# A further order of the steps of a hybrid SSD and gMLP layer, run on eight cores

## The chip, the cores and the metric

The kernel runs on the 8 cores of one Trainium2 chip, each with its own part of the batch and no exchange between them. The time is that of the slowest core, in microseconds (us) of the device. The times given are of single executions and their median; the profile is of one more execution, recorded on its slowest core.

## The reference, cut to what matters

One layer with two branches that read the same normalised input, for 4 prompts of 8192 rows and 32 short samples of 32 rows:

```
h = rms_norm(x, g_pre) * (1 + scale) + shift
z, xbc, dt_raw, u, v, gt = split(h @ w_in)
xbc = silu(causal_conv(xbc, width 4));   xs, B, C = split(xbc)
dt = softplus(dt_raw + dt_bias);         a = -exp(a_log)
y = ssd_scan(xs, dt, a, B, C, state) + d_skip * xs
ssd_out  = y * silu(z)
gmlp_out = silu(gt) * u * (W_s @ layer_norm(v) + b_s)
mix = concat(ssd_out, gmlp_out) @ w_out
out = x + gate * rms_norm(mix, g_post)
```

The outputs are `out` for prompts and samples, the last rows before the convolution, the last scan states, and the normalised v of the samples.

## The kernel before, in words

**Tiling.** A core has one half of a prompt, 4096 rows, in 16 super-blocks of 256 rows (n = 16), and 128 rows of samples as a last one. Part 1 scans the first half of the prompt (stream F), which gives the state and the convolution's last rows at the start of the core's own half, and beside it computes the gMLP branch of the core's own rows (stream M). Its results go to scratch in memory (`ht_scr`, `gc_scr`). Part 2 reads them back, computes the SSD branch of the core's rows, and the output projection.

**What sets the order.** The function `make_plan` writes one list of steps. Each of the five engine programs (`pe_prog`, `act_prog`, `dve_prog`, `pool_prog`, `sp_prog`) walks the whole list and issues, for each step, only that engine's share. So an engine keeps the order of the list in its own instructions, and the engines are tied to each other by semaphores alone: to move a step past one that no common engine works on changes nothing. Two steps that take turns at the same PSUM buffer (`psG` has two banks, which the steps take in turn; `psX`, `psQ` and `psO` are single) wait for each other through `g_free`, `taps`, `q_free` and `o_free`.

**The steps**, with the lines of the profile. A step is written as (name, super-block, tile), and the list adds it with `add(condition, name, ...)`.

- `xb`, `xa`, `tp`, `sl`: the convolution of two blocks of 128 channels. `xb` is 32 matmuls of 128x259 (L959) into `psX`; `xa` is the last tap with bias, two ScalarE operations psX to acc (L1259); `tp` are the three other taps, six VectorE operations (L1488); `sl` is the SiLU of acc into bufA or BC, on ScalarE (L1281). The next `xb` needs the last taps of the one before it.
- `g`, `ge`, `u`, `ue`: gate and u of the gMLP branch. 16 matmuls (L923) twice over per step; `ge` is a SiLU on ScalarE (L1335), `ue` a product on VectorE (L1533).
- `v`, `vs`, `vn`: v (L982), its statistics on VectorE, its normalisation on ScalarE (L1357) and the product with the weights on GpSimd (L831). For the samples' block `vn` also holds two VectorE products (L1558, L1561) that wait for loads into xin. `mx` and `me`: the spatial product and its use (L1080, L1568).
- `dt`, `dq`, `dp`, `cu`, `ce`: the step widths. `dt` is 32 small matmuls (L996); `dp` on ScalarE is Exp and Ln (L1287, L1289), then two VectorE operations (L1598, L1601); `cu` are small fp32 matmuls (L1008 to L1020); `ce` is Exp on ScalarE (L1301, L1304), then a VectorE product.
- `sq`, `rv`, `xs`, `tr`, `ev`: a super-block's norm and transposition.
- `tf`, `tb`, `bt`, `xd`, `hd`, `ms`, `hu`: the scan's state in part 1, `hu` being a VectorE sum H + psQ (L1510).
- Part 2, twice per super-block (a half iteration of 128 rows): `sg` (L1120) makes the exponents of the decay, `ew` is their Exp on ScalarE (L1388), in two parts of two operations, `em` the product with mCBT on GpSimd (L860), `hu` on ScalarE is the copy of H into Hbf (L1379), `z`/`ze` the gate z and its SiLU on ScalarE (L923, L1346), `ym`/`ye` the output of the scan (L1130 to L1139, L1688), `o` the output projection (L1155), `oe` its norm: Square on ScalarE (L1396), a small step on VectorE (L1696), a power on GpSimd (L875), a product on VectorE (L1700) and the sum with the residual on GpSimd (L878). `hc` on GpSimd copies the convolution's three rows. `shd` are four products on GpSimd (L866), once.

ScalarE's functions come in tables. A load of a table (ACT_TABLE_LOAD) isn't written in the kernel: it is put ahead of a function that the table in place doesn't hold, and the profile gives it the line of that function.

**Where the order is set.** `part1(k)` is called for k = 0 to 17; for k = 2 to 15 both streams are in full work. `last_of_part1` is the last call of part 1, written out by hand. `part2(i)` for i = 1 to 16 calls `half` twice; `conv(t, ...)` inside it adds the convolution of the next super-block, which for i = 1 is there in the second half only, and for i = 16 not at all. `tail` follows.

Of the kernel before, what the change touches and what calls it, by code (L numbers as in the profile page):

```python
# [39 lines left out]
def make_plan(n):  # L40
# [8 lines left out]
    def f_ok(s):  # L49
        return 0 <= s < n  # L50
# [4 lines left out]
    def add(ok, *step):  # L55
        if ok:
            plan.append(step)

    def part1(k):
# [23 lines left out]
        add(scan, "xd", fp, 0)
        add(ct(0), "xa", g, ct(0, 1))
        add(mp1, "mx", m - 1, 1)
        add(ml, "ge", m, 0)
# [6 lines left out]
        add(scan, "tb", fp)  # L93
        add(scan, "bt", fp)
# [75 lines left out]
    def last_of_part1():  # L170
# [3 lines left out]
        def seq(*steps):  # L174
# [28 lines left out]
    def part2(i):  # L203
# [17 lines left out]
        def half(j, c, t):  # L221
# [1584 lines left out]
```

## Time and profile before

| | |
|---|---|
| median of 3 executions | 1582.01 us (1580.62 to 1751.29) |
| the profiled execution | 1582.45 us |
| its span, from first to last instruction of the slowest core | 1580.8 us |
| spans of the 8 cores | 1569.7 to 1580.8 us |
| busy in the span: TensorE | 1426.9 us (90%) |
| VectorE | 1017.2 us (64%) |
| ScalarE | 861.0 us (54%) |
| GpSimd | 630.9 us (40%) |
| TensorE's mean granted clock, slowest core | 0.954 |

The 1.65 us between the span and the time of that execution lie outside the program's instructions. Part 1 fills the time up to about 840 us, part 2 the rest. TensorE is the busiest engine; its weight loads run beside its matmuls and are counted apart.

### The profile page before, as it was taken

The numbers are of one execution on the slowest core, as the hardware profiler recorded it, in microseconds if no ns is written. First come the engines' busy times: TensorE is split into PE (matmuls) and PEld (weight loads), VectorE is DVE, ScalarE is ACT, GpSimd is POOL, SyncE is SP. The second block draws the span as 40 slices with busy tenths as digits, with TensorE's granted clock in tenths as the row PEclk, the third lists the DMA queues.
The fourth block names the chain that finished last, engine by engine and source line by source line (L and its number), as shares of the span: only waits on it lengthen the run. The fifth ranks groups of instructions, "written<-read, shape, count | busy, mean of one in ns | idle before, by whom it ended". The sixth has DMA issues, their size and how long they took to land.

```text
span 1580.8 us, 34423 instructions; the slowest of 8 cores (1569.7 to 1580.8 us)
## 1 busy us (share of the span) xinstructions
PE 1426.9 (90%) x11958; PEld 1006.6 (64%) x11958; DVE 1017.2 (64%) x2076; ACT 861.0 (54%) x1489; POOL 630.9 (40%) x478
## 2 busy tenths in 40 slices
PE   5677999999999999998877999999999999999775
PEld 2455767777777777776664666666666666666532
DVE  0256757777777777775644666776766667767532
ACT  1245546666656556654533666566666665666531
POOL 0201212222222222222214566666666666666363
PEclk9668999999999999999987999999999999999887
DMA  8995112333343122212225122112221122222012
GB/s 248 195 183 170 67 62 80 101 103 107 108 108 93 71 80 81 81 54 68 67 68 141 68 81 81 67 69 81 81 80 54 69 81 81 81 81 74 28 63 107
DMA packets 75735, 144.82 MB, mean 92 GB/s; under 512 B 9613, under 2 KB 46487, under 8 KB 75567
## 3 DMA queue, kind: packets, MB, share of 16 engines
q1 hardware_dynamic: 55599, 104.31, 19.6%
q0 software_dynamic: 19968, 38.31, 11.1%
q8 instruction: 101, 1.65, 0.4%
q14 instruction: 67, 0.55, 0.1%
HBM read 121.02 MB, written 38.39 MB: 101 GB/s over the span
## 4 chain that ended last, share of the span: by engine, by line
PE 62%; DVE 14%; issue 8%; ACT 7%; POOL 5%; DMA 3%; SPq 0%; DVEq 0%; ACTq 0%; POOLq 0%
PE psX L959 15%; PE psO L1155 15%; PE psG L923 12%; DVE acc L1488 6%; PE psO L982 5%; POOL EW L860 3%; DVE tmpo L1700 3%; ACT EW L1388 2%; DMA wx<-w_in 2%; PE psG L1028 2%; PE psG L1120 2%; ACT L1287 1%; POOL small L875 1%; ACT acc L1259 1%; DVE xs L1419 1%
## 5 line engine op out<-in xcount | busy, mean ns | idle before, releaser
L1488 DVE SCALAR_TENSOR_TENSOR acc<-psX,smallc,acc 128x256 f32<-128x256 f32 (+1 forms) x1092 | 443.4, 472 | 79.9 <-ACT acc L1259 79.9
L959 PE MATMUL psX<-hT,wx 128*128 128x259 bf16 (+1 forms) x2912 | 371.3, 283 | 54.6 <-DVE acc L1488 47.7
L959 PEld LDWEIGHTS psX<-hT,wx 128*128 128x128 bf16 x2912 | 285.1, 101 | 128.6 <-issue 66.8
L1259 ACT ACTIVATE acc<-psX,smallc 128x256 f32<-128x256 f32 (+1 forms) x364 | 198.6, 558 | 221.5 <-PE psX L959 219.9
L860 POOL TENSOR_TENSOR EW<-EW,mCBT 128x1024 bf16<-128x1024 bf16 x66 | 139.6, 2126 | 205.4 <-ACT EW L1388 205.4
L755 POOL TENSOR_TENSOR small<-small,smallc 128x2 f32<-128x2 f32 (+1 forms) x33 | 23.0, 697 | 346.4 <-DVE small L1429 346.4
L923 PE MATMUL psG<-hM,wu 128*128 128x256 bf16 (+1 forms) x1088 | 126.7, 270 | 11.2 <-ACT sgt L1335 6.4
L923 PE MATMUL psG<-hM,wg 128*128 128x256 bf16 (+1 forms) x1088 | 127.2, 271 | 9.7 <-DVE bufC L1533 7.7
L1155 PE MATMUL psO<-wout,gC 128*128 128x512 bf16 x528 | 130.5, 392 | 4.2 <-DVE tmpo L1700 4.2
L923 PE MATMUL psG<-hT,wz 128*128 128x256 bf16 (+1 forms) x1088 | 128.3, 272 | 1.4 <-ACT bufB L1346 1.1
L1281 ACT ACTIVATE bufA<-acc 128x512 bf16<-128x512 f32 (+1 forms) x132 | 81.9, 621 | 84.0 <-DVE acc L1488 83.5
L831 POOL TENSOR_TENSOR vhat<-vhat,gvBb 128x1024 bf16<-128x1024 bf16 x33 | 70.6, 2140 | 140.5 <-ACT vhat L1357 140.5
L1155 PE MATMUL psO<-wout,bufB 128*128 128x512 bf16 x528 | 126.5, 384 | 0.0
L849 POOL TENSOR_TENSOR M<-DA,cmB 128x1024 bf16<-128x1024 f32 x66 | 124.0, 1903 | 0.7
L923 PEld LDWEIGHTS psG<-hM,wu 128*128 128x128 bf16 x1088 | 101.4, 98 | 31.5 <-issue 16.2
L982 PE MATMUL psO<-wv,hM 128*128 128x512 bf16 x528 | 119.3, 379 | 0.0
L923 PEld LDWEIGHTS psG<-hM,wg 128*128 128x128 bf16 x1088 | 102.6, 98 | 21.5 <-issue 10.3
L923 PEld LDWEIGHTS psG<-hT,wz 128*128 128x128 bf16 x1088 | 101.8, 98 | 18.0 <-issue 3.3
L878 POOL TENSOR_TENSOR res<-res,tmpo 128x1024 f32<-128x1024 f32 x33 | 77.6, 2353 | 50.6 <-DVE tmpo L1700 50.6
L1155 PEld LDWEIGHTS psO<-wout,gC 128*128 128x128 bf16 x528 | 51.5, 101 | 56.5 <-issue 11.3
L1155 PEld LDWEIGHTS psO<-wout,bufB 128*128 128x128 bf16 x528 | 50.9, 99 | 56.8 <-issue 3.2
L982 PEld LDWEIGHTS psO<-wv,hM 128*128 128x128 bf16 x528 | 50.4, 98 | 54.6
(183 smaller groups left out, 2255.0 us busy)
## 6 DMA issues: line engine op xcount, KB each, us to landing
xin<-xp SPq DMA_DIRECT2D x32, 512.0 KB, 4.4
xin<-xc SPq DMA_DIRECT2D x32, 512.0 KB, 4.3
res<-xc SPq DMA_DIRECT2D x32, 512.0 KB, 4.5
yc<-res POOLq DMA_DIRECT2D x32, 512.0 KB, 3.9
ada<-w_ada SPq DMA_DIRECT2D x8, 1024.0 KB, 10.4
ht_scr<-hM SPq DMA_DIRECT2D x16, 512.0 KB, 2.8
gc_scr<-bufC SPq DMA_DIRECT2D x16, 512.0 KB, 2.7
hT<-ht_scr SPq DMA_DIRECT2D x16, 512.0 KB, 4.0
```

The source lines that it names most:

```text
L831: e.tensor_tensor(out=vhat[j][:], in0=vhat[j][:], in1=gvB[:], op=ALU.mult).then_inc(vg_full, 1)
L849: e.tensor_tensor(out=M2[:, hh * 8:(hh + 1) * 8, :], in0=DA[:, 16 * ch + 8 * hh:16 * ch + 8 * hh + 8][:, :, None].to_broadcast([128, 8, 128]),
L860: e.tensor_tensor(out=EW[:, hh * 8:(hh + 1) * 8, :], in0=EW[:, hh * 8:(hh + 1) * 8, :], in1=mCBT[:, hh:hh + 1, :].to_broadcast([128, 8, 12 ...
L878: e.tensor_tensor(out=res[m % 2][:], in0=res[m % 2][:], in1=tmpo[:], op=ALU.add).then_inc(res_sum, 1)
L923: r = e.matmul(psG[slot][:, c * TS:(c + 1) * TS], lhsT=w_[:, kc, (2 * t + c) * 128:(2 * t + c + 1) * 128], rhs=h[:, kc, c0:c0 + TS], start ...
L959: r = e.matmul(dst, lhsT=wx[:, kc, (2 * t + c) * 128:(2 * t + c + 1) * 128], rhs=hT[g % 2][:, kc, 4:132] if g == 2 * n else hT[g % 2][:, k ...
L982: r = e.matmul(psO[:, cbk * 512:(cbk + 1) * 512], lhsT=hM[s % 2][:, kc, j * 128:(j + 1) * 128], rhs=wv[:, kc, cbk * 512:(cbk + 1) * 512], ...
L1155: r = e.matmul(psO[:, cbk * 512:(cbk + 1) * 512], lhsT=src[:, kc % 8, j * 128:(j + 1) * 128], rhs=wout[:, kc, cbk * 512:(cbk + 1) * 512], ...
L1259: e.activation(out=dst, in_=src, func=AF.Identity, scale=cw[:, i, 3:4], bias=cb[:, i:i + 1]).then_inc(acc_full, 1)
L1281: e.activation(out=dst, in_=acc[m % 2][:, :, 0:W], func=AF.Silu).then_inc(conv_out, 1)
L1488: op = e.scalar_tensor_tensor(out=dst, in0=src, scalar=cw[:, i, k:k + 1], in1=dst, op0=ALU.mult, op1=ALU.add)
L1700: e.scalar_tensor_tensor(out=tmpo[:], in0=psO[:], scalar=small[:, 26:27], in1=GG[v][:], op0=ALU.mult, op1=ALU.mult).then_inc(o_free, 1)
```

## The change

The change is in `make_plan` alone: the same 2779 steps, in another order, in `part1`, in `last_of_part1` and in `half` of part 2. What each step issues, its waits, buffers and semaphores are as before. Cut to what the prediction speaks of:

```diff
@@ part1(k) @@
         add(ml, "v", m, 0)
         add(ct(0), "sl", g, ct(0, 1))
+        add(ct(1), "xa", g, ct(1, 1))
         add(ml, "u", m, 0)
         add(ml, "vs", m, 0)
         add(ml, "ue", m, 0)
-        add(ct(1), "xa", g, ct(1, 1))
+        add(conv or ml, "dt", k)
+        add(conv or ml, "dq", k)
         add(scan, "ms", fp)
         add(ml, "vn", m, 0)
         add(ct(1), "xb", g, ct(1, 1))
-        add(scan, "hu", fp)
         add(f_ok(fn), "xs", "F", fn)
-        add(conv or ml, "dt", k)
-        add(conv or ml, "dq", k)
         add(ml, "g", m, 1)
-        add(ml, "ge", m, 1)
         add(ct(1), "tp", g, ct(1, 1))
         add(conv or ml, "dp", k)
-        add(k == GATE_AT(n), "gt", 0)
+        add(ml, "ge", m, 1)
         add(ct(2), "xb", g, ct(2, 1))
+        add(scan, "hu", fp)
         add(conv or ml, "cu", k)
         add(ct(2), "xa", g, ct(2, 1))
+        add(ct(1), "sl", g, ct(1, 1))
         add(conv or ml, "ce", k)
...
         add(ml, "g", m, 3)
+        add(ct(4), "sl", g, ct(4, 1))
+        add(ml, "mx", m, 0)
         add(mn, "tr", "M", m + 1, 1)
+        add(ml, "u", m, 3)
         add(mn, "ev", "M", m + 1, 1)
         add(ml, "ue", m, 3)
         add(ml, "me", m, 0)
-        add(ml, "u", m, 3)
-        add(ct(4), "sl", g, ct(4, 1))
-        add(ml, "mx", m, 0)
@@ last_of_part1 @@
...
+            ("ge", s, 0), ("z", 0, 0), ("u", s, 0), ("ze", 0, 0), ("tp", n + 1, 0), ("ue", s, 0),
+            ("xb", n + 1, 1), ("g", s, 1), ("vn", s, 0), ("ue", s, 1), ("sl", n + 1, 0), ("xa", n + 1, 1),
...
@@ part2(i), half @@
+            add(i == n and j == 0, "shd")
+            add(s_, "ew", a, j, 0)
+            add(s_, "em", a, j, 0)
             add(s_, "sg", a, j, 0)
-            add(s_, "ew", a, j, 0)
-            add(i == n and j == 0, "shd")
-            add(s_, "zs", a, j)
+            conv(p + 1, "sl")
             add(o_, "o", c, t, 3)
-            add(s_, "ms", a, j)
-            add(s_, "sg", a, j, 1)
             add(s_, "ew", a, j, 1)
             add(s_, "em", a, j, 1)
...
+            add(s_, "ym", a, j, 0)
             add(zv and j == 0, "gl", i)
-            add(s_, "ym", a, j, 0)
+
+            add(s_, "ym", a, j, 1)
+            conv(p + 2, "sl")
+            add(s_, "ye", a, j, 1)
             for z_ in zs_[1:]:
                 add(zv and z_ is not None, "z", i, z_)
                 add(zv and z_ is not None, "ze", i, z_)
-
-            add(s_, "ye", a, j, 1)
-            add(s_, "ym", a, j, 1)
-            conv(p + 2, "sl")
```

**On ScalarE in part 1.** A stretch of a steady iteration of `part1`. `vhat` is `vn`, `dtw` is `dp`, `sgt` is `ge`, `acc` is `xa`, `exF` and `EX` are `ce`, `hT` is `ev`, `bufA` is `sl`, `xs` is `sq`. Before:

```order
L1357 ACTIVATE vhat<-psO,small 128x1024
L1335 ACTIVATE sgt<-psG 128x512
L1287 ACTIVATE dtw<-dtw 128x64
L1289 ACTIVATE dtw<-dtw 128x64
L1259 ACTIVATE acc<-psX,smallc 128x256 x2
L1301 ACTIVATE exF<-psG 128x64
L1304 ACTIVATE EX<-psG 128x3x32
L1236 ACTIVATE hT<-psG,modfm,gm 128x256 x4
L1281 ACTIVATE bufA<-acc 128x512
L1209 ACTIVATE xs,small<-xin 128x1024 x2
L1281 ACTIVATE bufA<-acc 128x512
```

And now:

```order
L1357 ACTIVATE vhat<-psO,small 128x1024
L1287 ACTIVATE dtw<-dtw 128x64
L1289 ACTIVATE dtw<-dtw 128x64
L1335 ACTIVATE sgt<-psG 128x512
L1259 ACTIVATE acc<-psX,smallc 128x256 x2
L1281 ACTIVATE bufA<-acc 128x512
L1301 ACTIVATE exF<-psG 128x64
L1304 ACTIVATE EX<-psG 128x3x32
L1236 ACTIVATE hT<-psG,modfm,gm 128x256 x4
L1209 ACTIVATE xs,small<-xin 128x1024 x2
L1281 ACTIVATE bufA<-acc 128x512
```

The Exp and Ln of `dp` now stand ahead of the SiLU of `ge`, and one SiLU of `sl` stands ahead of the Exp of `ce`.

**On ScalarE in part 2.** One half iteration. `EW` is `ew`, `Hbf` is `hu`, `tmpo` is `oe`, `BC` is `sl` (in the next half `bufA`), `bufB` is `ze`, `Btm` is `bt`. Before:

```order
L1259 ACTIVATE acc<-psX,smallc 128x256 x2
L1388 ACTIVATE EW<-psG 128x512 x4
L1379 CAST Hbf<-H 128x1024
L1396 ACTIVATE tmpo,small<-psO 128x1024
L1281 ACTIVATE BC<-acc 128x512
L1259 ACTIVATE acc<-psX,smallc 128x256 x2
L1346 ACTIVATE bufB<-psG 128x512 x2
L1281 ACTIVATE BC<-acc 128x512
L1325 COPY Btm<-psG 128x256
```

And now:

```order
L1259 ACTIVATE acc<-psX,smallc 128x256 x2
L1388 ACTIVATE EW<-psG 128x512 x2
L1281 ACTIVATE BC<-acc 128x512
L1388 ACTIVATE EW<-psG 128x512 x2
L1379 CAST Hbf<-H 128x1024
L1396 ACTIVATE tmpo,small<-psO 128x1024
L1259 ACTIVATE acc<-psX,smallc 128x256 x2
L1346 ACTIVATE bufB<-psG 128x512
L1281 ACTIVATE BC<-acc 128x512
L1346 ACTIVATE bufB<-psG 128x512
L1325 COPY Btm<-psG 128x256
```

A SiLU now stands between the two pairs of Exp, and the last `sl` of the half stands between the two `ze`.

**On VectorE at the end of part 1.** The samples' block. `xin` are the two products of `vn` that wait for loads, `acc` is `tp`, `bufC` is `ue`. The difference:

```order
 L1568 TENSOR_TENSOR bufC<-psQ,bufC 128x8x128
 L1616 TENSOR_TENSOR EX<-EX,dtw 128x16
+L1488 SCALAR_TENSOR_TENSOR acc<-psX,smallc,acc 128x256 x6
+L1533 TENSOR_TENSOR bufC<-psG,sgt 128x2x128
 L1553 SCALAR_TENSOR_TENSOR small<-small 128x1
 L1558 TENSOR_TENSOR xin<-xin 128x1024
 L1561 TENSOR_TENSOR xin<-xin 128x1024
-L1533 TENSOR_TENSOR bufC<-psG,sgt 128x2x128
-L1488 SCALAR_TENSOR_TENSOR acc<-psX,smallc,acc 128x256 x6
```

The taps of one `tp` and one `ue` now stand ahead of the two products that wait.

## Rows read from the trace of the kernel before

**Rows 1.** Windows, part 2 and part 1: length, busy PE, PEld, DVE, ACT, POOL; clock, DMA

```profile
883.96:926.13 42.17, 41.48 (x347) 28.32 (x345) 29.81 (x55) 26.24 (x43) 26.78 (x17) 1.00 0.22 76
...
349.16:390.08 40.92, 38.51 (x361) 29.64 (x359) 30.53 (x69) 24.73 (x45) 10.78 (x11) 1.00 0.38 104
```

**Rows 2.** Chain that ended last, in a half of part 2: start, us, what

```profile
1072.39 1.28 DVE tmpo L1700
1073.67 1.97 DVE acc L1488 x5
...
1075.78 1.96 PE psX L959 x16
```

**Rows 3.** Timeline of ScalarE in the same half: start, us, instruction, idle before

```profile
1066.27 1.09 ACT L1388 ACTIVATE EW<-psG 128x512 bf16<-128x512 f32 x2
1067.58 1.08 ACT L1388 ACTIVATE EW<-psG 128x512 bf16<-128x512 f32 x2 [0.23 <-PE psG L1120]
1068.74 1.05 ACT L1379 CAST Hbf<-H 128x1024 bf16<-128x1024 f32 x1
...
1070.61 0.19 ACT L1396 ACTIVATION_READ_ACCUMULATOR tmpo<-psO 128x1 f32 x1
1070.82 1.28 ACT L1281 ACT_TABLE_LOAD   x1
1072.11 0.63 ACT L1281 ACTIVATE bufA<-acc 128x512 bf16<-128x512 f32 x1
1072.65 1.00 ACT L1259 ACTIVATE acc<-psX,smallc 128x256 f32<-128x256 f32 x2
```

**Rows 4.** Timeline of GpSimd in the same half

```profile
1067.55 4.22 POOL L860 TENSOR_TENSOR EW<-EW,mCBT 128x1024 bf16<-128x1024 bf16 x2 [5.44 <-ACT EW L1388]
```

**Rows 5.** Timeline of VectorE in the tail

```profile
1555.62 0.14 DVE L1696 TENSOR_SCALAR small<-small 128x1 f32<-128x1 f32 x1
1556.57 1.29 DVE L1700 SCALAR_TENSOR_TENSOR tmpo<-psO,small,GG 128x1024 f32<-128x1024 f32 x1 [0.81 <-POOL small L875]
```

**Rows 6.** Timeline of TensorE in the same half of part 2

```profile
1069.51 1.91 PE L923 MATMUL psG<-hT,wz 128*128 128x256 bf16 x16
```

**Rows 7.** Groups of ScalarE: count, busy us, mean ns, idle before

```profile
L1281 ACT ACT_TABLE_LOAD x47 | 60.3, 1283 | 0.9
L1388 ACT ACT_TABLE_LOAD x32 | 41.1, 1283 | 69.6 <-PE psG L1120 69.6
L1287 ACT ACT_TABLE_LOAD x19 | 24.4, 1283 | 4.2 <-DVE dtw L1585 3.9
```

**Rows 8.** Timeline of ScalarE in an iteration of part 1

```profile
370.44 1.20 ACT L1357 ACTIVATE vhat<-psO,small 128x1024 bf16<-128x1024 f32 x1
372.53 0.60 ACT L1335 ACTIVATE sgt<-psG 128x512 bf16<-128x512 f32 x1 [0.90 <-PE psG L923]
...
374.44 0.26 ACT L1287 ACTIVATE dtw<-dtw 128x64 f32<-128x64 f32 x1
```

**Rows 9.** Timeline of TensorE in the same iteration: matmuls that waited

```profile
353.54 1.91 PE L923 MATMUL psG<-hM,wu 128*128 128x256 bf16 x16 [0.39 <-ACT sgt L1335]
...
377.82 1.91 PE L923 MATMUL psG<-hM,wu 128*128 128x256 bf16 x16 [0.26 <-ACT EX L1304]
```

**Rows 10.** Timeline of TensorE in the first iteration

```profile
70.44 0.57 PE L996 MATMUL psG<-wx,hT 128*128 128x16 bf16 x16 [2.90 <-DMA wx<-w_in]
73.70 3.62 PE L959 MATMUL psX<-hT,wx 128*128 128x259 bf16 x16 [2.69 <-DVE acc L1488]
```

**Rows 11.** Timeline of TensorE: two long waits around the end of part 1

```profile
728.47 3.37 PE L959 MATMUL psX<-hT,wx 128*128 128x259 bf16 x16 [4.64 <-DMA hT<-ht_scr]
...
817.39 1.86 PE L923 MATMUL psG<-hM,wg 128*128 128x128 bf16 x16 [6.90 <-DVE bufC L1533]
```

**Rows 12.** Timeline of GpSimd in the last iteration of part 2

```profile
1509.02 7.47 POOL L866 TENSOR_TENSOR SH<-SH,totS 128x1024 f32<-128x1024 f32 x4
```

**Rows 13.** Timeline of TensorE in the last iteration of part 2

```profile
1518.71 0.64 PE L1139 MATMUL psQ<-EW,LX 128*64 128x128 bf16 x8 [4.35 <-POOL EW L860]
```

More of the change, by code:

```diff
@@ L79, in part1 @@
         mp1 = 0 <= m - 1 < n
+        add(ct(0), "xa", g, ct(0, 1))
+        add(ml, "ge", m, 0)
         add(scan, "tf", fp, 0)
         add(ct(0), "xb", g, ct(0, 1))
+        add(mp1, "mx", m - 1, 1)
+        add(scan, "xd", fp, 0)
         add(scan, "hd", fp)
[L83 to L86, printed above, removed]
         add(scan, "xd", fp, 1)
-        add(ct(0), "tp", g, ct(0, 1))
-        add(mp1, "me", m - 1, 1)
         add(scan, "tf", fp, 1)
@@ L93, in part1 @@
         add(scan, "tb", fp)
+        add(ct(0), "tp", g, ct(0, 1))
+        add(mp1, "me", m - 1, 1)
         add(scan, "bt", fp)
@@ L144, in part1 @@
         add(k < 2, "ws", k, 2)
+        add(ct(3), "tp", g, ct(3, 1))
+        add(ml, "ue", m, 2)
         add(ct(4), "xb", g, ct(4, 1))
@@ new lines, in last_of_part1 @@
+        seq(("g", m, 0), ("hc", n + 1), ("wss",), ("me", m - 1, 1), ("ge", m, 0), ("mx", m - 1, 1),
+            ("sq", "M", s), ("v", m, 0), ("hl", 1), ("rv", "M", s), ("u", m, 0), ("vs", m, 0), ("ue", m, 0),
+            ("xs", "M", s), ("dt", k), ("g", m, 1), ("vn", m, 0), ("dq", k), ("dp", k), ("ge", m, 1),
+            ("u", m, 1), ("ue", m, 1), ("cu", k), ("ce", k), ("tr", "M", s, 0), ("ev", "M", s, 0), ("ge", m, 2),
+            ("v", m, 1), ("tr", "M", s, 1), ("ev", "M", s, 1), ("g", m, 2), ("vs", m, 1), ("u", m, 2),
+            ("ue", m, 2), ("mx", m, 0), ("dt", k + 1), ("dq", k + 1), ("g", m, 3), ("vn", m, 1), ("ge", m, 3),
+            ("ue", m, 3), ("dp", k + 1), ("u", m, 3), ("me", m, 0), ("v", s, 0), ("mx", m, 1), ("vs", s, 0),
+            ("me", m, 1), ("cu", k + 1), ("xb", n + 1, 0), ("xa", n + 1, 0), ("ce", k + 1), ("g", s, 0),
+            ("ge", s, 0), ("z", 0, 0), ("u", s, 0), ("ze", 0, 0), ("tp", n + 1, 0), ("ue", s, 0),
+            ("xb", n + 1, 1), ("g", s, 1), ("vn", s, 0), ("ue", s, 1), ("sl", n + 1, 0), ("xa", n + 1, 1),
+            ("u", s, 1), ("z", 0, 1), ("ge", s, 1), ("tp", n + 1, 1), ("ue", s, 2), ("sl", n + 1, 1),
+            ("ze", 0, 1), ("tp", n + 1, 2), ("ge", s, 2), ("g", s, 2), ("xb", n + 1, 2), ("xa", n + 1, 2),
+            ("mx", s, 0), ("u", s, 2), ("g", s, 3), ("ge", s, 3), ("z", 0, 2), ("ze", 0, 2), ("u", s, 3),
+            ("ue", s, 3), ("ze", 0, 3), ("me", s, 0), ("z", 0, 3), ("sl", n + 1, 2))
@@ L234, in half @@
             add(s_, "tx", a, j)
-            conv(p, "sl")
             add(o_, "o", c, t, 1)
             sconv(*((2, 3) if j == 0 else ()))
-            add(s_, "em", a, j, 0)
             add(s_, "mc", a, j)
-            add(j == 1 and i < n, "hc", n + i + 1)
+            conv(p, "sl")
             conv(p + 1, "xb", "xa")
@@ L243, in half @@
             add(o_, "o", c, t, 2)
-            conv(p + 1, "tp")
             sconv(*((4, 5) if j == 0 else ()))
             add(i == n and j == 0, "sl", 2 * n, 5)
+            conv(p + 1, "tp")
             add(s_, "mz", a, j)
+            add(i == n and j == 0, "shd")
+            add(s_, "ew", a, j, 0)
+            add(s_, "em", a, j, 0)
             add(s_, "sg", a, j, 0)
-            add(s_, "ew", a, j, 0)
-            add(i == n and j == 0, "shd")
-            add(s_, "zs", a, j)
+            conv(p + 1, "sl")
             add(o_, "o", c, t, 3)
-            add(s_, "ms", a, j)
-            add(s_, "sg", a, j, 1)
             add(s_, "ew", a, j, 1)
             add(s_, "em", a, j, 1)
+            add(s_, "zs", a, j)
+            add(s_, "ms", a, j)
+            add(j == 1 and i < n, "hc", n + i + 1)
+            add(s_, "sg", a, j, 1)
             add(s_, "hu", a, j)
             add(o_, "oe", c, t)
+            conv(p + 2, "xb", "xa")
             nxt = (a, 1) if (j == 0 and a < n) else (a + 1, 0)
+            add(i == 1 and j == 0, "gg")
             add(s_ and a < n, "m2", *nxt)
-            conv(p + 1, "sl")
-            add(i == 1 and j == 0, "gg")
             conv(p + 2, "tp")
```

29 lines of the change are left out of this document (6 added, 23 removed).

## The prediction

> **What bounds the kernel now.** I read the granted clock and spans of the cores first, then windows of steady iterations, then the chain that ended last inside them, then the timeline of each engine over one iteration. The windows come out the same one after another: 42.17 us for an iteration of part 2 with TensorE busy for 41.48, and 40.92 us in part 1 with TensorE busy for 38.51, at full clock [rows 1]. So TensorE sets the pace, and all of its idle time is 0.7 us per iteration of part 2 and 2.4 us per iteration of part 1. A better order can't give more than 15 x 0.7 + 14 x 2.4 = 44 us there. What it can lose has no such limit, and the chain shows where. Through half of part 2 it doesn't stay on TensorE. It leaves it at the exponents `sg`, and goes by ScalarE's Exp and GpSimd's product to the norm of the output: tmpo at 1072.39, five taps at 1073.67, and only then the next `xb` at 1075.78 [rows 2]. This loop over four engines is as long as TensorE's own work. Any microsecond put on ScalarE between `sg` and `oe` lengthens the half.
>
> **The change, step by step.** Most moves change nothing: they move a step past steps of other engines. What is left are the changes within one engine.
>
> *ScalarE's tables.* Exp and SiLU don't share a table here: the trace has a load of 1283 ns at the first Exp after a SiLU and at the first SiLU after an Exp [rows 7]. The three groups shown hold 98 loads, and four small ones the other 6, so 104. I counted the turns from Exp or Ln to SiLU and back in ScalarE's order of before: 104 too, so the count can be trusted for the new order. There it is 198. Of the 94 more, 58 are in part 2, 2 in each of 29 halves, and 36 in part 1 and at its end. All together they are 94 x 1.283 = 121 us of ScalarE, which is busy for 861 us of 1581 and has room for them. So the sum isn't 121 us; what counts is which of them lie on a path.
>
> *Part 2, the first term.* Before, the four Exp of a half stand together. Now a SiLU (`sl`) stands between the two pairs. In time: the first pair ends at 1067.36 [rows 3]. Then come a load 1.28, the SiLU 0.63 and a load back 1.28 [rows 3], so the second pair begins at about 1070.6 in place of 1067.58, 3.0 us later. Behind it on ScalarE are queued the copy to Hbf and the Square of `oe`, whose end moves from 1070.80 [rows 3] to 1073.8. VectorE's small step, GpSimd's power and tmpo follow. Where GpSimd is free, tmpo begins 0.95 us after the small step's begin [rows 5]: so at 1073.9 + 0.95 = 1074.85. Before, it was at 1072.39 [rows 2], because GpSimd was still in its two products of 4.22 us until 1071.77 [rows 4]; that gave 0.5 us of cover. In the new order the second product begins when the second pair ends, at 1071.7, and takes 2.1 us, so it ends with the small step and isn't later. tmpo is 2.5 us later, and the five taps and the next `xb` with it. The removed load (the one ahead of `sl` behind `oe`) goes to `ze` and delays no one: the `xa` ahead of the taps needs no table and is done by 1074.9. Each half grows by 2.5 us: 29 halves (i = 1 has the convolution in its second half only, i = 2 to 15 in both) x 2.5 = 72.5 us. From below, the least is what TensorE's own wait gives: the first `z`, at 1069.51 [rows 6], takes the psG bank that the second pair has to free, at 1070.6 + 0.6 + 0.1 = 1071.3, so 1.8 us, and 29 x 1.8 = 52. From above it is the whole 3.0 us, 87.
>
> The other moves there cost nothing. `ym` hh = 1 ahead of the second `z`: its EW is ready at 1073.9, and TensorE, held up by the bank, comes to it at about 1075. The last `sl` ahead of the second `ze`: it waits for the taps and holds up that `ze`, the copy to Btm and the next `xa`, about 0.5 us of slack that the path over tmpo leaves at `xb`. `hc` behind `em` on GpSimd is 0.2 us, and its reader is the next super-block.
>
> *Part 1, steady, k = 2 to 15.* Now `dp` (Exp, Ln) stands ahead of `ge`, and an `sl` ahead of `ce`. Behind vhat, which ends at 371.64 [rows 8], ScalarE has to do: load, Exp, Ln, load, `ge`, two `xa`, `sl`, load, two Exp of `ce`. That is 3 x 1.28 + 4 x 0.26 + 0.60 + 1.00 + 0.63 = 7.1 us [rows 3, 8], without a gap, since the work of the others is there in time: to 378.75. TensorE's `u` needs the bank that the last Exp frees. It began at 377.82 [rows 9], and will at 378.9: 1.1 us later. The 0.39 us before the last `u` [rows 9] go, because `mx` now fills them, but `dt` ahead of `ms` and `xb` gives that back. 14 x 1.1 = 15 us. Below it is -5 (all cover, and 14 x 0.39 won), above 35 (2.5 us each, a `u` that waits with a halved clock behind it).
>
> *The first two iterations.* In k = 0, `dt` now stands ahead of the second `xb` on TensorE. It waits for the third part of wx until 70.44 [rows 10]. Before, that `xb` was done by then, and the next began at 73.70 with its taps out of the way. Now it begins at 71.0, takes 3.6 us at the low clock like the one at 73.70 [rows 10], and a tap chain of 2.4 us follows, so the next is at 77.2: 3.5 us. Two loads before `ce`, whose product stands ahead of the next taps on VectorE, give some 2 us in each of k = 0 and 1. Together 8 us; from 3 to 10.
>
> *End of part 1.* VectorE stood in the samples' `vn` waiting for two loads while its `ue` and taps were queued behind it, and TensorE idled 6.90 us [rows 11]. Those two stand ahead now, so TensorE can go on through an `xb`, `g`, `u` and `z`, about 5.5 us of work, though `vn` itself starts some 2.5 us later. I take -6; from -7 to +3.
>
> *Last iteration.* `shd`, 7.47 us of GpSimd [rows 12], stood between the two `em`, and TensorE waited 4.35 us for the second [rows 13], with tmpo late behind it. It stands ahead of both now, where GpSimd had been idle. -5; from -5.4 to 0.
>
> The later `hu` on VectorE frees psQ some 6 us later, but its next user `mx` comes 20 us after that. `gt`, once, is 14 us of the same work in another place. Sum: 72.5 + 15 + 8 - 6 - 5 = 84.5. Against the profiled execution's own time, 1582.45 us (the median of the runs is 1582.01): 1667 us. All lower ends give +38, 1620; all upper ends +135, 1717.
>
> A rule weighed against the trace: a load leaves no gap around it. The one at 1070.82 runs 1.28 us, the SiLU begins at 1072.11, and the load itself begins 0.02 us after the instruction ahead of it ended [rows 3]. The Trainium skill, "ScalarE: Activation LUTs", section "What ACT_TABLE_LOAD costs", gives the same 1283 ns and adds a drain of about 1380 ns for every switch. By that rule the estimate would be 1.38 us more for each added load on a path; the trace doesn't agree.
>
> **The rivals.**
>
> *The clock falls.* For: after an idle time of 4.64 us, sixteen matmuls took 3.37 us [rows 11] in place of 1.96 [rows 2], and in the new part 1 TensorE will stand for 2.7 us ahead of one `u`. Against: that is shorter. If it fell once per iteration: 14 x 1.41 = 20 more, 1687 us. In the Trainium skill, "TensorE: Matmul & The Clock Gate", section "HAM oscillation — how this bites in real kernels", idle gaps inside a loop bring the slow clock again in each round; by that rule the time would be this one.
>
> *Only the bank wait counts.* If the path over tmpo has slack that I don't see, a half grows by 1.8 us, not 2.5: 1667 - 20 = 1647 us. Against: the chain of before goes over tmpo in every half.
>
> *Each switch costs more than its load*, 2.66 us in all: 58 + 28 + 4 added loads on paths x 1.38 = 124 more, 1791 us. Against: the rows shown.
>
> *The loads don't come onto the path (not slower).* If ScalarE changed tables while it waits for its input, or fewer turns needed a load than I count, the SiLU between the Exp would cost 0.6 us under GpSimd's cover of 0.5. Then remain -6, -5, -5 and +3: 1569 us. It decides if the groups of table loads don't grow from 104, or if the second pair of Exp begins less than 0.5 us later. Against: before the first Exp, ScalarE had been idle, and its load still stands after the wait, with 69.6 us of idle time ahead of the 32 loads [rows 7]; and between the pairs there is no idle time to hide one in.
>
> **How the numbers follow.** Forecast 0.73, with a range of its own of 1645 to 1690. Clock 0.08, bank wait alone 0.11, dearer switch 0.02, loads off the path 0.06. The range of 1632 to 1695 leaves out the last two, and of the first three what their bounds put outside. Two per cent, 32 us, is about what a measurement here can tell from no change: 1569 us is inside it, and the other cases are beyond on the slow side. Faster 0.01, same 0.05, slower 0.94.
>
> **What would show it.** ACT_TABLE_LOAD x198, ScalarE's busy time near 980 us. An iteration of part 2 of 47.2 us and one of part 1 of 42.0. In part 2 a wait of 1.8 us ahead of the first `z`, for ScalarE's EW, and some 1 us ahead of the first `xb` for the taps. In part 1 a wait of over 2 us ahead of `u` for EX. No 6.90 us wait at the samples' `vn`, no 4.35 us in the last iteration, the third `xb` at 77. It is wrong if the count stays near 104, if the half grows by less than 1.8 us, or if the clock in the steady windows leaves 1.00.

## The result and the profile after

The changed kernel takes 1684.57 us (median of 4 executions, 1677.81 to 1712.74), the kernel before beside it 1583.21 us. The ratio is 1.0632, with a 95% interval of 1.056 to 1.0703: slower by 6.3%. The profiled execution took 1679.04 us, its span is 1677.5 us on core 6. In some executions the cores of one die run at a lower clock for a while; the ratios leave those out.

The busy line of the page and the groups of table loads answer to the table and to [rows 7] of before:

```profile
PE 1436.8 (86%) x11814; PEld 1011.0 (60%) x11958; DVE 1021.0 (61%) x2076; ACT 971.1 (58%) x1583; POOL 632.1 (38%) x478
```

```profile
L1388 ACT ACT_TABLE_LOAD x61 | 78.3, 1283 | 66.4 <-PE psG L1120 65.9
L1281 ACT ACT_TABLE_LOAD x49 | 62.9, 1283 | 8.3 <-DVE acc L1488 7.4
L1346 ACT ACT_TABLE_LOAD x31 | 39.8, 1283 | 3.0 <-PE psG L923 2.5
L1287 ACT ACT_TABLE_LOAD x19 | 24.4, 1283 | 0.3
L1335 ACT ACT_TABLE_LOAD x18 | 23.1, 1283 | 2.7 <-PE psG L923 2.1
L1301 ACT ACT_TABLE_LOAD x16 | 20.5, 1283 | 0.3
```

With four loads in three small groups these make 198, against 104. ScalarE is busy for 110 us more, and is still idle 42% of the time. VectorE and GpSimd have the work they had (1021.0 and 632.1 us busy, 1017.2 and 630.9 before).

**Windows.** An iteration of part 2 and one of part 1 (length, busy PE, PEld, DVE, ACT, POOL; clock, DMA share, GB/s), which answer to [rows 1]:

```profile
1139.80:1186.55 46.75, 41.60 (x340) 28.20 (x345) 29.76 (x55) 30.89 (x46) 26.86 (x18) 1.00 0.22 69
391.48:435.58 44.10, 39.76 (x353) 30.53 (x359) 30.80 (x70) 27.08 (x47) 10.78 (x12) 0.96 0.37 96
```

Part 2 went from 42.17 to 46.75 us with the same work on TensorE, so all of it is waiting. Part 1 went from 40.92 to 44.10, and here TensorE's busy time grew too, by 1.25 us, with the granted clock at 0.96: the same matmuls became slower.

**Part 2, a half iteration.** ScalarE's timeline, which answers to [rows 3]:

```profile
1151.32 1.08 ACT L1388 ACTIVATE EW<-psG 128x512 bf16<-128x512 f32 x2
1152.42 1.28 ACT L1281 ACT_TABLE_LOAD   x1
1153.71 0.63 ACT L1281 ACTIVATE BC<-acc 128x512 bf16<-128x512 f32 x1
1154.36 1.28 ACT L1388 ACT_TABLE_LOAD   x1
1155.66 1.09 ACT L1388 ACTIVATE EW<-psG 128x512 bf16<-128x512 f32 x2
```

The chain that ended last, from the second load on (pieces of "issue" left out), which answers to [rows 2]:

```profile
1154.36 1.28 ACT L1388
...
1156.15 0.59 ACT EW L1388
1156.74 0.93 ACT Hbf L1379
1157.67 0.68 ACT tmpo L1396
...
1159.17 0.57 POOL small L875
...
1159.83 1.28 DVE tmpo L1700
1161.12 1.97 DVE acc L1488 x5
```

And what TensorE waits for in that half and the next (start, us, instruction, idle before and what ended it), which answers to [rows 6]:

```profile
1156.40 1.91 PE L923 MATMUL psG<-hT,wz 128*128 128x256 bf16 x16 [1.68 <-ACT EW L1388]
1163.22 1.95 PE L959 MATMUL psX<-hT,wx 128*128 128x259 bf16 x16 [0.82 <-DVE acc L1488]
...
1186.55 1.95 PE L959 MATMUL psX<-hT,wx 128*128 128x259 bf16 x16 [0.74 <-DVE acc L1488]
```

To be seen are the load, SiLU, load between the pairs of Exp, 3.26 us from the end of one pair (1152.40) to the start of the next; the second load, at 1154.36, is also the head of the chain. TensorE meets it twice: 1.68 us at the bank that the second pair frees, and 0.8 us at the taps behind tmpo.

**Part 1, a steady iteration.** ScalarE ahead of the second `u`, which answers to [rows 8], and TensorE's matmuls there, which answer to [rows 9]:

```profile
433.64 1.20 ACT L1357 ACTIVATE vhat<-psO,small 128x1024 bf16<-128x1024 f32 x1
434.86 1.28 ACT L1287 ACT_TABLE_LOAD   x1
...
436.90 1.28 ACT L1335 ACT_TABLE_LOAD   x1
438.20 0.60 ACT L1335 ACTIVATE sgt<-psG 128x512 bf16<-128x512 f32 x1
438.69 1.01 ACT L1259 ACTIVATE acc<-psX,smallc 128x256 f32<-128x256 f32 x2
439.59 0.63 ACT L1281 ACTIVATE bufA<-acc 128x512 bf16<-128x512 f32 x1
440.24 1.28 ACT L1301 ACT_TABLE_LOAD   x1
441.53 0.22 ACT L1301 ACTIVATE exF<-psG 128x64 f32<-128x64 f32 x1
```

```profile
419.16 1.95 PE L959 MATMUL psX<-hT,wx 128*128 128x259 bf16 x16 [0.24 <-POOL hT L780]
435.58 1.96 PE L959 MATMUL psX<-hT,wx 128*128 128x259 bf16 x16 [0.75 <-DVE acc L1488]
442.04 3.30 PE L923 MATMUL psG<-hM,wu 128*128 128x256 bf16 x16 [2.50 <-ACT EX L1304]
```

Now and then the matmuls behind the same wait are not slow, as in this later row of the same trace:

```profile
618.36 1.91 PE L923 MATMUL psG<-hM,wu 128*128 128x256 bf16 x16 [2.50 <-ACT EX L1304]
```

`u` waits 2.50 us in place of 0.26, and its sixteen matmuls then take 3.30 us in place of 1.91. The transposes behind it take 0.92 in place of 0.61. Of the 13 intervals from one `cu` to the next between 162.71 and 743.83, 10 have a granted clock of 0.92 to 0.96, and 3 of 1.00, one of them the interval of the last row above. There is also a wait of 0.24 us, 0.40 in other iterations, for GpSimd's copy of the halo into hT, which before had none.

**Where the time went.** I took the same instructions in both traces as marks: the first `g` with a full clock, the `xb` that waits for hT from memory near the end of part 1 ([rows 11] has the one of before), the product that makes GG at the start of part 2, and the first `xb` of the samples' convolution. The other three marks of before:

```profile
143.22 1.91 PE L923 MATMUL psG<-hM,wg 128*128 128x256 bf16 x16 [0.99 <-DVE XDD L1502]
...
853.39 2.04 PE L1186 MATMUL psO<-tmpo,sel_s 5*128 5x512 f32 x2 [1.25 <-ACT GG L1374]
...
1476.36 1.08 PE L959 MATMUL psX<-hT,wx 128*128 128x128 bf16 x16 [0.48 <-DVE acc L1488]
```

and the four of after:

```profile
147.33 1.91 PE L923 MATMUL psG<-hM,wg 128*128 128x256 bf16 x16 [1.00 <-DVE XDD L1502]
...
770.87 3.62 PE L959 MATMUL psX<-hT,wx 128*128 128x259 bf16 x16 [5.96 <-DMA hT<-ht_scr]
...
893.87 2.04 PE L1186 MATMUL psO<-tmpo,sel_s 5*128 5x512 f32 x2 [1.25 <-ACT GG L1374]
...
1584.14 1.08 PE L959 MATMUL psX<-hT,wx 128*128 128x128 bf16 x16 [0.85 <-DVE acc L1488]
```

| stretch | before | after | difference | forecast |
|---|---|---|---|---|
| start to first `g` | 143.22 | 147.33 | +4.1 | +8 |
| to the `xb` on hT (steady part 1) | 585.25 | 623.54 | +38.3 | +15 |
| to GG (end of part 1) | 124.92 | 123.00 | -1.9 | -6 |
| to the samples' `xb` (part 2) | 622.97 | 690.27 | +67.3 | +72.5 |
| to the end (last iteration) | 104.44 | 93.36 | -11.1 | -5 |
| sum | 1580.8 | 1677.5 | +96.7 | +84.5 |

The sums of before and after are the spans. The two traces are of different cores, 1 and 6. Taken as means over all eight cores of each, the five differences are +1.8, +36.9, -1.7, +67.2 and -6.1 us: the first and the last row hold 2 and 5 us that belong to the two cores and not to the change. The end of part 1 and of part 2 lost their long waits, as the rows of after show: the samples' `g` waits 1.62 us in place of the 6.90 of [rows 11], and the product on EW 0.84 in place of the 4.35 of [rows 13].

```profile
863.80 1.05 PE L923 MATMUL psG<-hM,wg 128*128 128x128 bf16 x16 [1.62 <-DVE bufC L1533]
...
1618.16 0.41 PE L1139 MATMUL psQ<-EW,LX 128*64 128x128 bf16 x8 [0.84 <-POOL EW L860]
```

### The profile page after: what moved, and what is told of

It is laid out like the page before. It is cut to its first block, busy times and chain, and to the rows that moved or that the text cites. A ratio compares the mean times of both kernels' runs of the same rounds, so it can differ in the third digit from the quotient of the medians.

```text
span 1677.5 us, 34373 instructions; the slowest of 8 cores (1669.4 to 1677.5 us)
## 1 busy us (share of the span) xinstructions
PE 1436.8 (86%) x11814; PEld 1011.0 (60%) x11958; DVE 1021.0 (61%) x2076; ACT 971.1 (58%) x1583; POOL 632.1 (38%) x478
## 4 chain that ended last, share of the span: by engine, by line
PE 60%; DVE 12%; ACT 10%; issue 9%; POOL 5%; DMA 3%; SPq 0%; ACTq 0%; DVEq 0%; POOLq 0%
PE psX L959 16%; PE psO L1155 14%; PE psG L923 11%; DVE acc L1488 7%; PE psO L982 5%; DVE tmpo L1700 2%; ACT L1388 2%; PE psG L1120 2%; POOL EW L860 2%; DMA wx<-w_in 2%; PE psG L1028 2%; PE psG L936 2%; ACT EW L1388 1%; ACT L1301 1%; POOL small L875 1%
## 5 line engine op out<-in xcount | busy, mean ns | idle before, releaser
L1259 ACT ACTIVATE acc<-psX,smallc 128x256 f32<-128x256 f32 (+1 forms) x364 | 194.9, 564 | 206.7 <-PE psX L959 206.4
L923 PE MATMUL psG<-hM,wu 128*128 128x256 bf16 (+1 forms) x1088 | 139.6, 286 | 31.2 <-ACT EX L1304 29.8
L923 PEld LDWEIGHTS psG<-hM,wu 128*128 128x128 bf16 x1088 | 107.0, 103 | 54.5 <-issue 34.6
L1155 PE MATMUL psO<-wout,gC 128*128 128x512 bf16 x495 | 122.0, 390 | 5.7 <-DVE tmpo L1700 3.7
L1388 ACT ACT_TABLE_LOAD x61 | 78.3, 1283 | 66.4 <-PE psG L1120 65.9
L1696 DVE TENSOR_SCALAR small<-small 128x1 f32<-128x1 f32 x33 | 5.1, 154 | 163.2 <-ACT tmpo L1396 163.2
```

The costliest lines, as they stand in the source:

```text
L923: r = e.matmul(psG[slot][:, c * TS:(c + 1) * TS], lhsT=w_[:, kc, (2 * t + c) * 128:(2 * t + c + 1) * 128], rhs=h[:, kc, c0:c0 + TS], start ...
L1155: r = e.matmul(psO[:, cbk * 512:(cbk + 1) * 512], lhsT=src[:, kc % 8, j * 128:(j + 1) * 128], rhs=wout[:, kc, cbk * 512:(cbk + 1) * 512], ...
L1259: e.activation(out=dst, in_=src, func=AF.Identity, scale=cw[:, i, 3:4], bias=cb[:, i:i + 1]).then_inc(acc_full, 1)
L1388: e.activation(out=EW[:, 8 * hh + 4 * part_:8 * hh + 4 * part_ + 4, :], in_=psG[slot][:, :].rearrange("p (h l) -> p h l", h=4), func=AF.Ex ...
```

## The experiments

My theory: the added table loads on two paths of ScalarE cost nearly all, in part 2 by the path over tmpo and the bank of psG, in part 1 by the bank that `u` waits for, and there the wait also lets the clock fall. Rivals: another move of the change costs the time (the order on TensorE, VectorE or GpSimd), or the clock in part 1 fell for another reason.

### e1_part1_new and e2_part2_new: the two parts of the change apart

```diff
 e1: part1, last_of_part1 as changed
     half (part 2) as in the kernel before
 e2: part1, last_of_part1 as in the kernel before
     half (part 2) as changed
```

> The changed kernel with half() of part 2 in the old order: only part1 and last_of_part1 are new. From the two traces, between the same instructions, I read +4 us up to the first g, +38 from there to the reload of hT at the end of part 1 (a wait of 2.5 us ahead of u in each iteration, and matmuls at the halved clock behind it), and -2 to the start of part 2. My theory, that these stand by themselves: 1582 + 40 = 1622 us, an iteration of part 1 of 44.1 us, one of part 2 of 42.2 us. Rival, that part 1 pays only what I had forecast (1.1 us per iteration) and the rest comes from elsewhere: about 1600.

> The kernel before with half() of part 2 in the new order. Theory: +67 us over the 29 halves with the convolution (23.4 us in place of 21.1 each), -11 in the last iteration, where shd no longer stands between the two em: 1582 + 56 = 1638 us. Rival, that a part of this belongs to part 1's new order: under 1625.

Measured: e1 1618.05 us, ratio 1.023 (1.0214 to 1.0246). e2 1640.58 us, ratio 1.0371 (1.0353 to 1.039). The product of the two is 1.061, and the whole is 1.0632: the parts add up and don't act on each other. Part 2 gives some 59 us net of its gain in the last iteration, part 1 some 36 us. In e1 the steady window of part 1 is again 0.96 in clock, with the 2.50 us wait ahead of `u`.

### e3_act_order: only ScalarE's order taken back

```diff
@@ part1; in last_of_part1 the first of the two moves @@
-        add(conv or ml, "dp", k)
         add(ml, "ge", m, 1)
+        add(conv or ml, "dp", k)
...
-        add(ct(1), "sl", g, ct(1, 1))
         add(conv or ml, "ce", k)
...
         add(ct(2), "tp", g, ct(2, 1))
+        add(ct(1), "sl", g, ct(1, 1))
@@ half @@
             add(s_, "ew", a, j, 0)
...
-            conv(p + 1, "sl")
             add(o_, "o", c, t, 3)
...
+            conv(p + 1, "sl")
             conv(p + 2, "xb", "xa")
...
-            conv(p + 2, "sl")
             add(s_, "ye", a, j, 1)
...
                 add(zv and z_ is not None, "ze", i, z_)
+            conv(p + 2, "sl")
```

> The changed kernel with ScalarE's order alone put back in three places (ge ahead of dp, sl behind ce, in part 2 both sl behind the Exp pairs and behind the ze), so that it has 104 table loads again; all else of the new order stays. Theory, the table loads are the whole loss: what is left of the change gains, with an iteration of part 1 near 40.2 us, of part 2 near 42.2 us, -11 in the last one: 1563 us. Rival, other engines' new order costs as well (dt ahead of xb, ym ahead of z, hu late): 1600 or more.

Measured: 1571.35 us, ratio 0.9925 (0.9903 to 0.9948). The loads are 104 again, and the whole loss is gone with them. All other moves of the change together make the kernel 0.75% faster than before. I had expected 1563: the steady part 1 gained next to nothing, as its window shows. It is as long as that of [rows 1]:

```profile
377.31:418.22 40.91, 38.52 (x358) 29.56 (x359) 30.70 (x70) 24.63 (x45) 10.77 (x12) 1.00 0.42 103
```

### e6_sl_identity: the SiLU stays between the Exps, but needs no table

```diff
-                    e.activation(out=dst, ..., func=AF.Silu)
+                    fn_ = AF.Identity if g > n + 1 and g < 2 * n and t in (1, 4) else AF.Silu
+                    e.activation(out=dst, ..., func=fn_)
```

This kernel leaves out the SiLU of the blocks of the convolution that stand between the two pairs of Exp, in 28 halves of part 2; an Identity of the same size is in its place.

> The changed kernel in its own order, but the SiLU that stands between the two pairs of Exp in part 2 is an Identity, which needs no table: 28 halves have it (tiles 1 and 4 of the convolution of g = n + 2 to 2n - 1), so SiLU is left out for these. Theory, the loads make the loss and not the place of the sl: 142 loads, a half of 21.1 to 21.6 us in place of 23.4, 28 x 2.1 = 59 us less than the changed kernel, about 1622 us. Rival, the sl itself and the order of ym, z and ze cost a good part: a half over 22.3, over 1650.

Measured: 1614.33 us, ratio 1.0219 (1.0202 to 1.0236), so 70 us less than the changed kernel by the medians and 65 by the ratios. ScalarE's timeline shows Exp, Identity, Exp without a load, and the window of an iteration is 42.18 us long, the 42.17 of before:

```profile
1149.84 0.59 ACT L1389 ACTIVATE EW<-psG 128x512 bf16<-128x512 f32 x1
1150.31 0.63 ACT L1282 ACTIVATE bufA<-acc 128x512 bf16<-128x512 f32 x1
1150.83 1.09 ACT L1389 ACTIVATE EW<-psG 128x512 bf16<-128x512 f32 x2
```

```profile
1116.67:1158.85 42.18, 41.48 (x344) 28.35 (x345) 29.75 (x55) 25.34 (x42) 26.77 (x18) 1.00 0.23 76
```

So the operation between the pairs costs nothing by itself, and the other moves in part 2 together cost nothing in an iteration. The two loads around it cost all of part 2's term. I had expected about 1622, and the gain was larger.

### e4_v_ahead: matmuls of v in the wait of u

The second `v` is put ahead of the second `u`, to fill the 2.50 us with work.

```diff
         add(k < 2, "ws", k, 0)
+        add(full, "v", m, 1)
         add(ml, "u", m, 1)
...
         add(mn, "rv", "M", m + 1)
-        add(full, "v", m, 1)
```

> The changed kernel with the second v of a block (3.45 us of TensorE, ready by then) ahead of the second u, where TensorE waited 2.5 us for ScalarE's Exp; ScalarE's order and its 198 loads stay. Theory, the wait brings the lower clock behind it: both go, 14 x (2.5 + 1.5), an iteration of about 40.5 us at clock 1.00, about 1625 us in all. Rival 1, the wait alone costs, the clock would have fallen anyway: 14 x 2.5, 1644. Rival 2, ScalarE's chain bounds the iteration wherever TensorE waits: no change, 1679.

Measured: 1686.86 us, ratio 1.0669 (1.0649 to 1.0688), no gain at all. New waits came in, and the lower clock moved with them. Two iterations, the first with it and the second without:

```profile
353.26:397.31 44.05, 39.95 (x358) 30.61 (x359) 30.81 (x70) 26.97 (x47) 10.77 (x12) 0.96 0.37 97
413.37:456.80 43.43, 38.40 (x358) 29.68 (x359) 30.04 (x68) 26.73 (x46) 10.77 (x11) 1.00 0.37 98
```

```profile
363.11 2.83 PE L959 MATMUL psX<-hT,wx 128*128 128x259 bf16 x16 [2.46 <-DVE acc L1488]
...
451.37 1.96 PE L959 MATMUL psX<-hT,wx 128*128 128x259 bf16 x16 [2.46 <-DVE acc L1488]
```

With `u` later by a `v`, the `ue` on VectorE is later, and the taps queued behind it are too: the next `xb` waits 2.46 us for them. A step was moved past work that wasn't priced, which is the fault of the experiment and says nothing of the clock's price. Behind the wait of 2.46 us the clock falls as it did behind that of `u`: 10 of 13 intervals from `cu` to `cu` have 0.96 or 0.97 and 3 have 1.00, the same count as in the changed kernel. So the sentence in the next expectation, that this run "had no fall", holds for single iterations and not for the run.

### e5_fill: matmuls without a use in the same wait

Six matmuls of 128x512 on constants, into a bank that the transposes behind them write anyway. They move no step.

```diff
+                    if S == "F" and h == 0 and s >= 3:
+                        for _ in range(6):
+                            e.matmul(psG[slot][:, :], lhsT=wx[:, 0, 0:128], rhs=wx[:, 0, 0:512], ...)
                     for j in range(chunks(S, s)):
                         for kc in range(4):
                             r = e.transpose(
```

> The changed kernel, with six more matmuls of 128x512 (1.3 us) into the bank that the first tr of stream F has just taken, ahead of its transposes, which overwrite them; from s = 3 on. TensorE stands for 2.5 us behind that tr; nobody reads the tr in this time, and u still starts when ScalarE's Exp has ended. So the wait shrinks to 1.2 us and the start of u stays. Theory, the clock falls in the wait and costs by itself: the granted clock of the steady iterations is 1.00 and each is some 1.4 us shorter, about 18 us less than the changed kernel, 1663 us. Rival, the clock's fall costs nothing, since the other engines bound what follows u (the last experiment had no fall and the same time): 1680, whatever the clock does.

Measured: 1662.89 us, ratio 1.0522 (1.0504 to 1.0539): 21.7 us faster than the changed kernel by the medians, 17 by the ratios, with more work in it. The wait ahead of `u` is shorter by the fill and ends where it did, 6.33 us behind the start of the `xb` before it in both traces, and the matmuls behind it are fast again:

```profile
386.45 1.46 PE L936 MATMUL psG<-wx 128*128 128x512 bf16 x6
...
389.55 1.91 PE L923 MATMUL psG<-hM,wu 128*128 128x256 bf16 x16 [1.20 <-ACT EX L1307]
```

```profile
383.22:425.74 42.52, 39.68 (x364) 30.18 (x365) 30.81 (x70) 27.09 (x47) 10.78 (x12) 1.00 0.39 99
```

The window is 42.52 us at a clock of 1.00, against 44.10 at 0.96; all 13 intervals of part 1 have 1.00. So 1.58 us of an iteration is the clock alone, and 42.52 - 40.92 = 1.60 us is waiting.

### e9_sl_back: a shorter wait ahead of u

```diff
-        add(ct(1), "sl", g, ct(1, 1))
         add(conv or ml, "ce", k)
+        add(ct(1), "sl", g, ct(1, 1))
```

> The changed kernel with one step of part 1 put one place later: the SiLU of the second conv tile (bufA, 0.64 us on ScalarE) goes behind the exF and EX evictions for which the second u waits, as it stood in the kernel before; all other turns between SiLU and Exp stay (194 table loads instead of 198). The wait of u should come down from 2.50 to about 1.86 us. Theory A: in steady part 1 it is the length of this wait that lets the granted clock fall (it was 0.96 with 2.50, 1.00 with 1.20 where matmuls filled the rest), and 1.86 us, near the 1.68 that part 2 stands at clock 1.00, is short enough: u takes 1.91 us again, an iteration falls from 44.39 by 0.64 + 1.57 to 42.2 us, the whole by some 31 us, ratio to before about 1.044 (1652 us). Rival B: 1.86 us is still long enough and the clock stays at 0.96: 14 x 0.64 = 9 us, ratio about 1.058 (1675 us). In both cases the 2.50 us wait's length as such is not what costs most, the two differ by the clock alone.

Measured: 1683.35 us, ratio 1.063 (1.0612 to 1.0649), no gain. Theory A fell, and the rival's 9 us of gain didn't come either. An iteration in which both waits cost:

```profile
442.09 2.96 PE L923 MATMUL psG<-hM,wu 128*128 128x256 bf16 x16 [1.99 <-ACT EX L1304]
445.87 1.01 PE L936 MATMUL psG<-cmB,xs 128*128 128x128 bf16 x8 [0.81 <-ACT hT L1236]
446.67 5.07 PE L982 MATMUL psO<-wv,hM 128*128 128x512 bf16 x16
```

`u` waits 1.99 us, half a microsecond less, but the load now stands behind EX and ahead of `ev`, so the transposes wait 0.81 us for the bank that hT frees. The two waits stand close together, and the `v` behind them takes 5.07 us where the kernel before took 3.62. Four of the 13 intervals have a clock of 0.92 or 0.93 and three of 1.00, so the same two waits don't cost the same each time. A table load was moved from one path of TensorE to the next. This is also why I can't say how long a single wait must be for the clock to fall.

### e7_shd_ahead and e8_last_new: the two gains, each in the kernel before

```diff
 e7, in half
+            add(i == n and j == 0, "shd")
             add(s_, "em", a, j, 0)
...
-            add(i == n and j == 0, "shd")
 e8: last_of_part1 as changed, all else as in the kernel before
```

> The kernel before, with the four products of shd ahead of both em of the last iteration on GpSimd, nothing else. Theory, the last iteration's gain of 11 us in the changed kernel is this move: 1582 - 10 = 1572 us. Rival, it is the order of ym ahead of the z there, or another: 1577 or more.

> The kernel before with last_of_part1 in the new order alone (vn of the samples behind the taps; two more table loads). I had forecast -6 us, the traces of the whole change show -2 between the reload of hT and the start of part 2. Theory, the 6.9 us wait at the samples' vn goes, and two to four us come back ahead of cu, where g and dp changed places with a load each: 1578 to 1580. Rival, that wait was the only thing that changed: 1575.

Measured: e7 1573.44 us, ratio 0.9959 (0.9944 to 0.9973). e8 1578.08 us, ratio 0.9986 (0.9977 to 0.9995). The move of `shd` alone is worth 6.5 us. The new end of part 1 is worth 2 us.

### e10_best: e3 with the halo copy in its old place

```diff
@@ part1 of e3_act_order @@
+        add(cv, "hc", g)
         add(scan, "hd", fp)
         add(scan, "xd", fp, 1)
         add(scan, "tf", fp, 1)
-        add(cv, "hc", g)
```

> The changed kernel with ScalarE's order restored (as in the third experiment, 104 table loads, ratio 0.9925) and, in part 1, GpSimd's halo copy (hc) put ahead of the decay of H (hd) again. It should take away the wait of the third xb on GpSimd's hT copy, 0.24 and 0.40 to 0.41 us in turn, in some 14 iterations: 14 x 0.32 = 4.5 us, so 1567 us, ratio 0.9897. Rival: the decay, now later by the 0.21 us copy, or VectorE's taps behind xb, turn up as another wait of the same length, and the ratio stays at 0.9925 (1571).

Measured: 1572.31 us, ratio 0.9931 (0.9914 to 0.9947). This can't be told from e3. In its trace the wait for hT is gone, and over 13 intervals of `cu` it takes 542.7 us against 546.5 in e3, where 4.5 less was expected. Some 1.5 of these 3.8 us aren't the wait: one interval of e3 has a clock of 0.96 and is 42.41 us long, against 40.58 in e10. The profiled execution of e10 began these intervals 4 us later than that of e3 (164.25 and 160.20). The third `xb` was only 0.2 us later (78.58 and 78.37); behind it the same matmuls ran at the lower clock for longer, an `xb` 3.58 us in place of 1.96. In the times no gain shows. Both e3 and e10 beat the kernel before by about 0.7%, and the changed one by 6.7%.

## Why the prediction was right in part 2's mechanism and short in part 1

**The count.** 198 loads were forecast, and there are 198. ScalarE's busy time is 971 us (980 forecast). A load runs 1283 ns, and the next instruction begins 0.01 to 0.02 us after it: 1152.42 to 1153.71, 1154.36 to 1155.66. The rival of a dearer switch, 1791 us, is out; by that rule of the Trainium skill ("ScalarE: Activation LUTs", "What ACT_TABLE_LOAD costs") each of them would have shown 1.38 us more, and the trace doesn't agree.

**Part 2**, 72.5 forecast, 67.3 measured. The path was the one named. The second pair of Exp came 3.26 us after the first, and from its end at 1156.75 to tmpo were 3.08 us (3.17 in the forecast), and from tmpo to `xb` 3.39, as before. The waits of `z` (1.68, forecast 1.8) and `xb` (0.82 and 0.74, forecast about 1) agree. A half grew by 2.29 us, (46.75 - 42.17) / 2, in place of 2.5, and 29 x 2.29 = 66 us. e6 shows that it's the two loads and nothing else. The rival in which only the bank wait counts, 1.8 us each, is out. Most of the missing 0.2 can be read from the rows. The second pair begins 3.03 us later against the first. The cover at GpSimd takes 0.45 of that (0.5 forecast). Another 0.19 goes between the second pair and the small step, 3.32 us before and 3.13 after: the copy to Hbf had begun at 1068.74, behind VectorE's H, which ended at 1068.59, and that wait is gone. The forecast had moved the whole of it along.

**Part 1, steady**, 15 forecast, 38 measured. This is the term that was mis-sized, and it had two faults. From the end of vhat to `u` the forecast had 7.26 us, and the trace has 7.20 (434.84 to 442.04), so the three loads were priced rightly.

The first fault is the clock. The forecast put "a `u` that waits with a halved clock behind it" at the upper end of the range, and gave the rival "the clock falls" a chance of 0.08. It happened in 10 of 13 intervals: the granted clock was 0.92 to 0.96 and not 1.00, `u` took 3.30 us. The forecast named a clock below 1.00 in the steady windows as a sign of being wrong, and the sign was there, although the total came inside the range. e5 puts its price at 1.58 us of an iteration, where the rival had 1.41. Over the 13 intervals between the `cu` matmuls, 544.3 us before, 581.1 after and 564.4 in e5, it is 16.7 us in all, since in some of them (42.25 and 42.18 us long) the clock held.

The second fault is the waiting, 20.1 us over the same stretch in place of 15. An iteration waits 1.60 us more and not 1.1. The forecast compared with the kernel before, where `u` begins 6.18 us behind the end of vhat, with 0.90 us [rows 8] and 1.12 us of waits of ScalarE in them. The comparison that counts is e3, with the changed order on TensorE and without the added loads: there that stretch is 5.37 us (376.57 to 381.94), and 7.07 in the changed kernel (390.74 to 397.81), so the two added loads and the `sl` make `u` 1.70 us later, near the 1.60. No run parts the loads from the 0.63 us of the `sl` itself here, as e6 did in part 2. `hc` behind `hd` on GpSimd, which I had left out of the working, isn't the reason: e3 has the wait for hT too, and its iteration is as long as before. Further, 1.3 of the 38.3 us are a longer wait for hT from memory, 5.96 against the 4.64 of [rows 11].

The forecast argued against the clock's fall that 2.7 us was shorter than the one wait with a slow clock behind it, 4.64 us. One row says nothing of shorter waits, and the trace of after has both outcomes behind the same 2.50 us (442.04 and 618.36). The Trainium skill, "TensorE: Matmul & The Clock Gate", "HAM oscillation — how this bites in real kernels", tells of waits for DMA of some 3 to 5 us in a loop that bring the slow clock again in each round. The trace shows the same in most rounds, behind waits of 2.50 us, which are shorter than those.

**Start**, 8 forecast, 4.1 measured. The third `xb` came at 78.36 (77 forecast), behind a wait of 5.45 us for wx where [rows 10] had 2.90. The gain is in what followed, where other waits took in part of the delay. Cores of one execution differ by as much as the whole term: the first `g` stands at 138.69 to 146.75 us on the eight cores of before and at 142.54 to 147.33 after, +1.8 us in the mean. So it can't be settled from one trace each.

**End of part 1**, -6 forecast, -1.9 measured, and -2 in e8 by times. The 6.90 us wait went, but what is late next took most of it back: 2.31 us ahead of a `cu` and 2.08 ahead of a `g`, both for ScalarE (before, 1.55 for VectorE and 0.98 for ScalarE), then 1.25 ahead of a `z` and 1.62 ahead of the samples' `g`.

**Last iteration**, -5 forecast, -11.1 in the traces. e7 puts the move of `shd` at 6.5 us in the times. In the traces, the time from the samples' third waiting `xb` to the end is 85.2 to 85.6 us on seven cores of the kernel before, and 78.1 to 79.4 on the eight of e7, so 6 to 7 us. On core 1 of before, the profiled one, it is 89.2 us, with matmuls of `o` behind the 4.35 us wait that took 3.57 us, where the same ones took 1.89 in e3. So some 4 of the 11 us stand on that one core, and matmuls at the lower clock are the larger part of them. Over eight cores the whole stretch of the table lost 6.1 us in the mean, near the forecast.

The sum was short by 12.2 us: +23.3 in part 1, +4.1 at its end, -5.2, -3.9 and -6.1 elsewhere. The result stood as near as that by luck, because terms missed on both sides.

## What to carry to other kernels

Where a list of steps sets the order of every engine, count the turns between function tables of ScalarE in the new order before anything else: a step that costs 0.6 us cost 2.3 us per half iteration of part 2 when it stood between two Exp, and nothing when it stood behind them. Then ask of every wait of TensorE that grows in a loop not only how long it is but what speed the matmuls behind it will have; here that was worth 1.6 us in an iteration where the clock fell. To take a step out of one path, look at what its table load will then stand ahead of.

## What the runs showed of the chip that I had not expected

- The granted clock fell in most iterations (10 of 13 intervals) of a loop in which TensorE was still busy for 90% of the time (39.76 of 44.10 us). Matmuls behind a wait of 2.50 us ran 3.30 us in place of 1.91, which is the lower of the two levels, 1.2 GHz, for most of them. Part 2, with waits of 1.68 and 0.8 us, kept 2.4 GHz in its windows.
- Neither the length of the wait nor the sum of idle time decides alone. In the changed kernel `u` ran in 1.91 us at 618.36 and in 3.30 at 442.04, both behind 2.50 us. In e4 `xb` ran in 1.96 us at 451.37 and in 2.83 at 363.11, both behind 2.46 us, and a window of it with 5.0 us of idle time kept 1.00, where one of the changed kernel with 4.3 us had 0.96. What tells them apart stays open.
- Six useless matmuls in each iteration of part 1, 1.46 us of work, made the changed program some 17 us faster.
